# Eight of the 24 blocks of an adaLN weight: read and multiplied between later steps instead of in the prologue

**Trace summary.** One profiled execution on the slowest core, in us unless ns is written; L12 is line 12 of the kernel. 1 busy time (PEld: TensorE's weight loads), 2 busy tenths in 40 slices (PEclk: granted clock), 3 DMA queues, 4 the chain that ended last, 5 costly groups with the idle time before them and its releaser, 6 DMA issues.

```text
span 1434.5 us, 43687 instructions; the slowest of 8 cores (1404.8 to 1434.5 us)
## 1 busy us (share of the span) xinstructions
PE 1109.7 (77%) x16232; PEld 908.1 (63%) x16232; DVE 955.4 (67%) x1904; ACT 773.3 (54%) x1583; POOL 193.8 (14%) x323
## 2 busy tenths in 40 slices
PE   6894265655635468799889989988989989988976
PEld 6893154544522347577777777767767867876865
DVE  0010144556452388889988888988888988988764
ACT  1000011212322486878778787778678777867452
POOL 0001013244310002120020111102002102001000
PEclk9996585665658689799999999999999999998978
DMA  9989823895414645156665665556665664663654
GB/s 230 196 202 161 165 69 47 124 125 104 119 31 146 203 122 186 56 168 200 202 199 183 191 206 184 192 156 207 193 185 179 207 207 131 218 220 107 194 161 170
DMA packets 134827, 234.81 MB, mean 164 GB/s; under 512 B 43002, under 2 KB 44347, under 8 KB 134060
## 3 DMA queue, kind: packets, MB, share of 16 engines
q1 hardware_dynamic: 130720, 210.68, 48.2%
q0 software_dynamic: 1152, 18.12, 10.2%
q10 hardware_dynamic: 2748, 3.21, 0.9%
HBM read 236.37 MB, written 31.85 MB: 187 GB/s over the span
## 4 chain that ended last, share of the span: by engine, by line
PE 55%; DVE 17%; issue 10%; DMA 7%; ACT 7%; SPq 2%; DVEq 1%; POOL 0%; ACTq 0%; POOLq 0%
PE pv L196 35%; PE pa L196 19%; DMA sb_stg<-wblk 3%; DVE sb_acc L188 2%; DVE sb_nd L178 2%; SPq L1610 2%; ACT sb_junk L205 1%; DMA sb_wf<-w_ada 1%; ACT L205 1%; DVE sb_gt L188 1%; DMA sb_XY<-n 1%; DMA sb_wr<-wblk 1%; PE pa L1790 1%; ACT sb_NN L205 1%; DVE sb_mg L178 1%
## 5 line engine op out<-in xcount | busy, mean ns | idle before, releaser
L196 PE MATMUL pv<-sb_hTp,sb_wr 128*128 128x256 bf16 x1584 | 202.9, 285 | 5.9 <-ACT sb_hTp L205 2.0
L196 PE MATMUL pa<-sb_hTp,sb_wr 128*128 128x256 bf16 x1552 | 193.0, 282 | 3.0 <-DMA sb_wr<-wblk 1.4
L196 PEld LDWEIGHTS pv<-sb_hTp,sb_wr 128*128 128x128 bf16 x1584 | 154.9, 102 | 38.8 <-issue 12.4
L196 PEld LDWEIGHTS pa<-sb_hTp,sb_wr 128*128 128x128 bf16 x1552 | 152.5, 101 | 31.1 <-issue 6.8
L205 ACT ACT_TABLE_LOAD x78 | 100.1, 1283 | 40.6 <-PE pa L196 12.3
L188 DVE SCALAR_TENSOR_TENSOR sb_acc<-sb_QKr,sb_pconv,sb_acc 128x256 f32<-128x256 f32 x192 | 103.9, 582 | 11.8 <-ACT sb_acc L205 1.8
L196 PE MATMUL pv<-sb_sT,sb_wf 128*128 128x17 f32 x384 | 82.4, 375 | 5.8 <-DMA sb_wf<-w_ada 5.1
L196 PEld LDWEIGHTS pv<-sb_sT,sb_wf 128*128 128x128 f32 x384 | 82.3, 333 | 6.0 <-issue 6.0
L205 ACT ACTIVATE sb_NN<-pa 128x512 bf16<-128x512 f32 (+1 forms) x102 | 53.8, 542 | 37.5 <-PE pa L196 36.6
L178 DVE TENSOR_TENSOR sb_TT<-sb_TT,pv 128x256 bf16<-128x256 bf16 x128 | 53.9, 421 | 23.4 <-DVE sb_TT L178 4.0
L196 PE MATMUL pv<-sb_wr,sb_mg 128*128 128x256 bf16 x512 | 60.1, 277 | 6.5 <-DVE sb_mg L178 6.3
(11 more groups left out here) (570 smaller groups left out, 2867.4 us busy)
## 6 DMA issues: line engine op xcount, KB each, us to landing
sb_wr<-wblk SPq DMA_DIRECT2D x272, 512.0 KB, 4.7
wblk<-wblk_in POOLq DMA_DIRECT2D x34, 512.0 KB, 13.2
sb_stg<-wblk SPq DMA_DIRECT2D x34, 512.0 KB, 8.4
sb_wf<-w_ada SPq DMA_DIRECT2D x24, 512.0 KB, 9.9
sb_xh<-xall SPq DMA_DIRECT2D x16, 512.0 KB, 6.7
sb_xp<-xall SPq DMA_DIRECT2D x16, 512.0 KB, 5.1
y<-sb_xp SPq DMA_DIRECT2D x16, 512.0 KB, 3.2
sb_HsR<-S SPq DMA_DIRECT2D x8, 256.0 KB, 17.4
```

The lines of the kernel that those rows point to most:

```text
L196: return pe.matmul(out, lhsT=lhsT, rhs=rhs, start=start, stop=stop, skip_group_check=True)
```

**Timings so far.**

| | us |
|---|---|
| median of 3 runs | 1428.42 |
| lowest, highest | 1424.63, 1462.32 |
| the profiled execution | 1435.53 |
| its span, slowest core (core 6) | 1434.5 |
| spans of the 8 cores | 1404.8 to 1434.5 |

**Computes.**

```python
def mixer_layer(x, c, shift0, S0, conv0, C0, n0, m0, ...):
    ada_shift, ada_scale, ada_gate = jnp.split(jax.nn.silu(c) @ w_ada + b_ada, 3, axis=-1)
    h = rmsnorm(x, g_norm) * (1.0 + ada_scale[:, None]) + ada_shift[:, None]
    p = h @ w_in                                   # 1024 -> 6800 columns
    ...                                            # token shift, rwkv7_mix, conv, mlstm_chunkwise
    merged = jax.nn.sigmoid(gl_a) * (out_a @ w_up_a) + jax.nn.sigmoid(gl_b) * (out_b @ w_up_b)
    x = x + ada_gate[:, None] * (merged @ w_out)
```

**Change tried.** The blocks 16 to 23 (the gate's) leave the prologue. Two new kinds of items stand in the samples' order: `gs` n, in which SyncE reads block 16 + n into the fifth ring tile, and `ga` n, in which TensorE multiplies it (16 f32 matmuls of a 128 x 128 block with 17 columns) into a PSUM ring slot and VectorE adds the bias. The last one also spreads the gate over the tokens, now in the fifth ring tile. The casts are tied to earlier blocks. The item `gates` moves from before the convolution to after `r5` of the third head pair. The prompt's `states` item may stand later in its list.

```diff
@@ -30,7 +30,7 @@
 CASTS = [(1, 2, 0), (7, 2, 0), (3, 2, 1), (9, 2, 1), (5, 2, 2), (11, 2, 2), (0, 1, 2), (29, 2, 3), (31, 2, 3)] + [(b, 2, 4) for b in range(13, 21, 2)]
 CASTS += [(b, 2, 5) for b in (33, 35, 21, 23, 25, 27)] + [(NBLK, 1, 5)] + [(b, 2, 6) for b in range(37, 69, 2)]
 
-GATES = ((2, 1), (5, 2), (8, 3), (11, 4), (14, 5), (17, 6), (19, 7), (21, 8), (22, 9))
+GATES = ((1, 1), (3, 2), (5, 3), (7, 4), (9, 5), (11, 6), (12, 7), (14, 8), (15, 9))
 NF = 5
 
 
@@ -303,7 +303,7 @@
     k.SETS = [s]
     k.twb, k.Vt, k.bon = sb("f_tw", (128, 128)), sb("Vt", (128, 512), MX), sb("bon", (128, 8))
     k.Hs_in, k.H0s, k.Hn, k.Ho = sb("Hs_in", (128, 16, 64)), sb("H0s", (128, 16, 64)), sb("Hn", (128, 16, 64)), sb("Ho", (128, 16, 64))
-    k.GTx = k.Ho[:].rearrange("p s j -> p (s j)").rearrange("p (k t) -> p k t", t=128)
+    k.GTx = k.wf[4][:].rearrange("p (k t) -> p k t", t=128)
     k.st8, k.st8b = sb("st8", (128, 8, 4)), sb("st8b", (128, 8, 4))
     k.g8 = {n: sb("g_" + n, (8, 128)) for n in ("sp", "Bn", "a", "M", "t")}
     k.G4, k.negM, k.m0T, k.dec8 = sb("G4", (8, 4, 128)), sb("negM", (8, 128)), sb("m0T", (8, 16)), sb("dec8", (8, 16))
@@ -371,7 +371,7 @@
     halves = [t[:, 512 * i:512 * i + 512] for t in v for i in range(2)]
     k.QA = Ring(nc, "prompt_act", [a[0][:], a[1][:], halves[0]])
     k.QV = Ring(nc, "prompt_dve", halves[1:])
-    k.ada = [v[1][:, 0:512], v[1][:, 512:1024], v[2][:, 0:512]]
+    k.ada = [v[1][:, 0:512], v[1][:, 512:1024]]
 
 
 def sl_(e):
@@ -404,14 +404,13 @@
         i = mm(pe, pb[:, kk * 17:(kk + 1) * 17], k.csig[:, kk * 128:(kk + 1) * 128], k.ident[0:17, 0:17])
     i.then_inc(RV.full, 1)
     pe.wait_ge(k.RV.free, 1)
-    for blk in range(24):
+    for blk in range(16):
         pe.wait_ge(*m.at(f"wf{blk % NF}", blk))
         ws = k.wf[blk % NF][:].rearrange("p (k n) -> p k n", n=128)
         for kk in range(8):
             i = mm(pe, k.ada[blk // 8][:, blk % 8 * 17:blk % 8 * 17 + 17], ws[:, kk, :], k.sT[:, kk, :], start=kk == 0, stop=kk == 7)
         i.then_inc(*m.put("ada", blk))
-        if blk == 15:
-            pe_head(k)
+    pe_head(k)
 
 
 def pe_head(k):
@@ -427,6 +426,16 @@
         i.then_inc(RA.full, 1)
 
 
+def pe_S_ga(k, n):
+    pe, m, RV = k.pe, k.m, k.RV
+    pe.wait_ge(*m.at("wf4", 16 + n))
+    pb = RV.fill(pe, "ga", n)[:, 0, 0:17]
+    ws = k.wf[4][:].rearrange("p (k n) -> p k n", n=128)
+    for kk in range(8):
+        i = mm(pe, pb, ws[:, kk, :], k.sT[:, kk, :], start=kk == 0, stop=kk == 7)
+    i.then_inc(RV.full, 1)
+
+
 def pe_S_gates(k):
 
     pe, m, RV = k.pe, k.m, k.RV
@@ -475,7 +484,7 @@
     pe, m, RA, RV = k.pe, k.m, k.RA, k.RV
     pe.wait_ge(*m.at("hT", 0))
     pe_proj_fm(k, ((1, 7), (3, 9), (5, 11), (0,)), 13, "PSb")
-    pe.wait_ge(*m.at("gT"))
+    pe.wait_ge(*m.at("init"))
     pe.wait_ge(*m.at("sh0"))
     pb = RV.fill(pe)
     for c in range(13):
@@ -1061,6 +1070,15 @@
     tt(v, k.A_T[:], k.A_T[:], k.gT.unsqueeze(2).to_broadcast([128, 8, 17]), ALU.mult).then_inc(*V.put("init"))
 
 
+def dve_S_ga(k, n):
+    v, V, RV = k.nc.vector, k.V, k.RV
+    pb = RV.take(v)[:, 0, 0:17]
+    ts(v, k.GT[:, n, :], pb, k.bgT[:, n:n + 1], None, ALU.add).then_inc(*V.frees(RV))
+    if n == 7:
+        v.wait_ge(*V.last)
+        cp(v, k.GTx.rearrange("p k (s t) -> p k s t", t=8), k.GT[:, :, 1:17].unsqueeze(3).to_broadcast([128, 8, 16, 8])).then_inc(*V.put("gT"))
+
+
 def dve_S_gates(k):
     v, V, RV = k.nc.vector, k.V, k.RV
     two = lambda t: t[:].rearrange("p (b c) -> p b c", b=2)
@@ -1081,10 +1099,6 @@
     tt(v, hv, hv, Ab, ALU.mult).then_inc(*V.put())
     v.wait_ge(*V.last)
     tt(v, hT[:].rearrange("p k (s t) -> p k s t", t=8), hv, Bb, ALU.add).then_inc(*V.put("hT", 0))
-    v.wait_ge(*m.at("ada", 23))
-    tt(v, k.GT[:], k.ada[2][:, 0:136].rearrange("p (k s) -> p k s", s=17), k.bgT.unsqueeze(2).to_broadcast([128, 8, 17]), ALU.add).then_inc(*V.put())
-    v.wait_ge(*V.last)
-    cp(v, k.GTx.rearrange("p k (s t) -> p k s t", t=8), k.GT[:, :, 1:17].unsqueeze(3).to_broadcast([128, 8, 16, 8])).then_inc(*V.put("gT"))
 
 
 def dve_S_sh(k):
@@ -1590,12 +1604,19 @@
     sp.dma_start(out=k.cs["ident"][:], in_=k.cd["ident"]).then_inc(*m.dma("consts"))
     sp.dma_start(out=k.pfeat[:], in_=k.pf).then_inc(*m.dma("consts"))
     sp.dma_start(out=k.pgate[:], in_=k.pg).then_inc(*m.dma("consts"))
-    for blk in range(24):
+    for blk in range(16):
         if blk >= NF:
             sp.wait_ge(*m.at("ada", blk - NF))
         sp.dma_start(out=k.wf[blk % NF][:], in_=k.w_ada[blk]).then_inc(*m.dma(f"wf{blk % NF}", blk))
     sp.wait_ge(*m.at("csig"))
     sp.dma_start(out=k.XY[0:16, 0:SHIFT_W], in_=k.shift0).then_inc(*m.dma('sh0'))
+
+
+def sp_S_ga(k, n):
+    sp, m = k.nc.sync, k.m
+    if n:
+        sp.wait_ge(*k.RV.filled("ga", n - 1))
+    sp.dma_start(out=k.wf[4][:], in_=k.w_ada[16 + n]).then_inc(*m.dma("wf4", 16 + n))
 
 
 def sp_S_state(k, what, hp):
@@ -1628,7 +1649,7 @@
 def sp_S_begin(k):
     sp, m = k.nc.sync, k.m
     sp_pieces(k, 2)
-    sp.wait_ge(*m.at('ada', 23))
+    sp.wait_ge(*m.at('ada', 15))
     sp_S_state(k, "S", 0)
     sp_pieces(k, 4)
     sp.wait_ge(*m.at('hT', 0))
@@ -1677,6 +1698,8 @@
             sp_pieces(k, 10)
         elif name == "shl":
             sp_S_shl(k)
+        elif name == "gs":
+            sp_S_ga(k, *at)
         elif name == "cvs":
             sp_S_cvs(k, *at)
         elif name == "g4":
@@ -1697,7 +1720,7 @@
 
 def sample_order():
 
-    order = [("sh",), ("vt",), ("r1", 0), ("shl",), ("gates",)]
+    order = [("sh",), ("vt",), ("r1", 0), ("shl",)]
     rw, ml = [], []
     for hp in range(4):
         rw += [("r1", hp)] if hp else []
@@ -1707,7 +1730,14 @@
     rw, ml = rw + [("rend",)], ml + [("mend",)]
     order += [("cv",), ("qk",), ("tap", 0), ("tap", 1), ("cvs", 0), ("tap", 2), ("cvs", 1), ("tap", 3), ("cvs", 2), ("cs",), ("tm", 1), ("tm", 2), ("tm", 3), ("if",), ("g4",)]
     both = sorted([((i + 0.5) / len(rw), 0, it) for i, it in enumerate(rw)] + [((i + 0.5) / len(ml), 1, it) for i, it in enumerate(ml)])
-    return order + [it for _, _, it in both]
+    order += [it for _, _, it in both]
+    loads = [("g4",), ("r5", 0), ("r7", 0), ("r10", 0, 0), ("r3", 1), ("r5", 1), ("r7", 1), ("r10", 1, 0)]
+    for n, it in enumerate(loads):
+        order.insert(order.index(it) + 1, ("gs", n))
+    for n, it in enumerate(loads[1:] + [("r3", 2)]):
+        order.insert(order.index(it), ("ga", n))
+    order.insert(order.index(("r5", 2)) + 1, ("gates",))
+    return order
 
 
 
@@ -1746,7 +1776,7 @@
     order = []
     for s in range(-2, NS + 1):
         order += section_stages(s)
-    last = order.index(("Y", 4 * NS - 1))
+    last = max(order.index(("Y", 4 * NS - 1)), order.index(("mu", NS - 1, 1)))
     return order[:last + 1] + [("states",)] + order[last + 1:]
...
```

More of the change, by code:

```diff
@@ L3021, in pe_program @@
     pe_prologue(k)
-    sample = {"gates": pe_S_gates, "sh": pe_S_sh, "vt": pe_S_vt, "shl": pe_S_shl, "r1": pe_S_r1, "r2": pe_S_r2, "r3": pe_S_r3, "r4": pe_S_r4, "r5": pe_S_r5, "r6": pe_S_r6, "r7": pe_S_r7, "r8": pe_S_r8, "r9": pe_S_r9, "r10": pe_S_r10, "r11": pe_S_r11, "r12": pe_S_r12, "tm": pe_S_tm, "qk": pe_S_qk, "cv": pe_S_cv, "cvs": pe_S_cvs, "if": pe_S_if, "g4": pe_S_g4, "m1": pe_S_m1, "m2": pe_S_m2, "m3": pe_S_m3, "m4": pe_S_m4, "m5": pe_S_m5, "m6": pe_S_m6, "m7": pe_S_m7, "m8": pe_S_m8}
+    sample = {"ga": pe_S_ga, "gates": pe_S_gates, "sh": pe_S_sh, "vt": pe_S_vt, "shl": pe_S_shl, "r1": pe_S_r1, "r2": pe_S_r2, "r3": pe_S_r3, "r4": pe_S_r4, "r5": pe_S_r5, "r6": pe_S_r6, "r7": pe_S_r7, "r8": pe_S_r8, "r9": pe_S_r9, "r10": pe_S_r10, "r11": pe_S_r11, "r12": pe_S_r12, "tm": pe_S_tm, "qk": pe_S_qk, "cv": pe_S_cv, "cvs": pe_S_cvs, "if": pe_S_if, "g4": pe_S_g4, "m1": pe_S_m1, "m2": pe_S_m2, "m3": pe_S_m3, "m4": pe_S_m4, "m5": pe_S_m5, "m6": pe_S_m6, "m7": pe_S_m7, "m8": pe_S_m8}
     for name, *at in k.sorder:
@@ L3058, in dve_program @@
     dve_head(k)
-    sample = {"gates": dve_S_gates, "sh": dve_S_sh, "shl": dve_S_shl, "rend": dve_S_rend, "r1": dve_S_r1, "r2": dve_S_r2, "r3": dve_S_r3, "r3b": dve_S_r3b, "r4": dve_S_r4, "r5": dve_S_r5, "r6": dve_S_r6, "r7": dve_S_r7, "r8": dve_S_r8, "r11": dve_S_r11, "r12": dve_S_r12, "cv": dve_S_cv, "qk": dve_S_qk, "cvs": dve_S_cvs, "tap": dve_S_tap, "cs": dve_S_cs, "if": dve_S_if, "g4": dve_S_g4, "mend": dve_S_mend, "m1": dve_S_m1, "m2": dve_S_m2, "m3": dve_S_m3, "m4": dve_S_m4, "m5": dve_S_m5, "m6": dve_S_m6, "m7": dve_S_m7, "m8": dve_S_m8}
+    sample = {"ga": dve_S_ga, "gates": dve_S_gates, "sh": dve_S_sh, "shl": dve_S_shl, "rend": dve_S_rend, "r1": dve_S_r1, "r2": dve_S_r2, "r3": dve_S_r3, "r3b": dve_S_r3b, "r4": dve_S_r4, "r5": dve_S_r5, "r6": dve_S_r6, "r7": dve_S_r7, "r8": dve_S_r8, "r11": dve_S_r11, "r12": dve_S_r12, "cv": dve_S_cv, "qk": dve_S_qk, "cvs": dve_S_cvs, "tap": dve_S_tap, "cs": dve_S_cs, "if": dve_S_if, "g4": dve_S_g4, "mend": dve_S_mend, "m1": dve_S_m1, "m2": dve_S_m2, "m3": dve_S_m3, "m4": dve_S_m4, "m5": dve_S_m5, "m6": dve_S_m6, "m7": dve_S_m7, "m8": dve_S_m8}
```

**Predicted.** The prediction took the kernel as bound by its transfers until about 170 us and by TensorE after the samples. Gain 26 us (22 + 4) against cost 30 us (17 + 13) gave 4 us slower, 1432 us; range 1410 to 1452.

**After the run.** New time over old: 1.0117, so slower.

| | before | changed |
|---|---|---|
| median, us | 1427.2 | 1442.53 |
| lowest, highest, us | 1424.63, 1462.32 | 1438.58, 1449.26 |
| ratio to before, 95% interval | | 1.0117 [1.0085, 1.015] |
| spans of the 8 cores, us | 1404.8 to 1434.5 | 1421.2 to 1437.5 |

A forecast was written before the change was run, and what follows sets the result against it.

The forecast's parts named there:

- Blocks leave the prologue: In the prologue, eight of 24 w_ada reads, 4.2 MB at 186 GB/s, leave the transfer-bound stretch: about 22 us gained.
- the gate transposes' 4 us: Two gate transposes of about 2 us each leave a busy place before the samples' steps: 4 us more gained.
- Half of the multiplications on the chain, 17 us: In the samples' steps, eight blocks cost TensorE 27 to 42 us; half lands on the chain: 17 us lost.
- The stall of 13 us: In the samples' steps, the third block's read stands behind C and n loads in the sync queue: near 13 us lost.
- Everything after the samples only moves along: After the samples the kernel is bound by TensorE and only moves with the earlier parts.
- The way to the faster side: In the samples' steps, TensorE's idle time swallows most blocks and the queue drains before the third: 26 us less about 10, 1412 us.

**Why the prediction was right in direction and wrong in its terms.**

The prediction was 1432 us, 4 us slower, from a gain of 26 us and a cost of 30. It measured 1442.5 us: a gain of about 20 us and a cost of about 35. That 30 lies near 35 is luck: of its two terms one was twice too large and the other half the size.

**The main cause.** The changed kernel is slower because the eight late blocks of `w_ada` are read while the DMA engines are full. GpSimd's casts of the projection weights (six within some 17 us, 1 MB read and 0.5 MB written each), the next pair's states and the late block share the engines, which are 100% busy from 220 to 250 us, and TensorE, in order, sits idle for 35.4 us in sum before late blocks (mean over the cores). With the casts of the first two head pairs moved to the third and fourth and the late reads left as they were, this idle time fell to 0.9 us, and the first three pairs fell from 185.9 to 153.4 us; the whole kernel took 1428.2 us, 14 less, because the moved casts cost 17.8 us in the fourth pair. With the late reads left out and the multiplications kept, the kernel took 1415.7 us, 26.8 less.

**Blocks leave the prologue: right, but 22 us was too much.** The step was 4.2 MB at the 186 GB/s of the prologue. With no late reads and only one of the eight multiplications the kernel took 1407.7 us, about 20 us less than before, and the gate transposes' 4 us are part of that. The end of the wait for the weight piece moved by 14.6 us on the mean of the cores (166.7 to 152.1), not 22. The bytes went; the rate did not hold. From 100 to 150 us the changed kernel's slowest core moved 151 and 118 GB/s, against 183 and 136 before. Why the rate fell was not tried. The 4 us for the transposes fit: the steps begin 19.7 us earlier, 5.1 more than the piece.

**Half of the multiplications on the chain, 17 us: the term was too large.** With the multiplications but no late reads the kernel took 1415.7 us, and with seven of the eight multiplications left out as well 1407.7: 8 us for seven that keep TensorE busy for some 22. Some may stand where TensorE waits for VectorE anyway. The price was too high as well: the step took the prologue's 3.4 us for the price at full clock and divided it by the mean granted clock, 0.64, to get 5.3 us. In the steps a block takes 3.4 to 3.6 us at a granted clock of 0.50 (1.2 GHz) and 1.96 us at 1.00 (2.4 GHz), on every core. So 3.4 us is the price at the lower level, though the profile shows a granted clock of 1.00 for the prologue; why the two do not fit there is not shown.

**The stall of 13 us: right in kind, wrong in cause, place and size.** It was placed at the third block alone, because its read comes behind the C and n loads in the sync queue, and the other reads were said to have room. The reads cost 26.8 us beside the multiplications (1442.5 - 1415.7) and 28 us beside a quarter of them (1435.7 - 1407.7). The third block did wait, about 7 us on five of the eight cores, but the second waited most, 15.4 us in the mean and up to 27 us, and the sixth and seventh waited too. And the queue was not the cause: with two reads put ahead of the state load the kernel took 1442.3 us, and with all eight on ScalarE's queue 1446.9 us. The step took the time for which the queue is held as that queue's own; it is held because the engines are full: with the casts out of the way the same C load held the queue for 1.31 us instead of 14.50. The row that said so was at hand: 87% busy engines from 250 to 300 us before the change. The prediction used it only for the width of its range.

**"Everything after the samples only moves along": right, within the scatter.** From the fourth pair to the samples' tail 64.5 us became 65.2, and the gain of the kernel without late reads and with one multiplication (about 20 us) came through to the end. The part behind took 987 to 994 us in all the profiled kernels, in no order that the edits explain.

**The way to the faster side (1412 us, the queue drains in time)** did not come about for the same reason. It is near what the multiplications without late reads give, 1415.7 us.

What stays open: whether the DMA engines themselves or the memory behind them set the pace in the full stretch was not separated; they moved 129 GB/s at a share of 1.00 there and 179 GB/s at 1.02 in the prologue. Moving the casts shortened the first three pairs by 12.6 us in the kernel before too, where no late read waits. And with the casts away the changed kernel still needs 153.4 us for them, 14.8 more than the kernel before with the same casts moved, of which less than 1 us is a wait for a block. Multiplications that no longer fall into other waits would explain this; it was not shown.

**What to carry to other kernels.**

Before a read is moved into a later phase, sum what all queues move there in the stretch between its issue and its use: at the share of 1.00 seen here the reads landed late in every place and in either queue that was tried, and the row before the change (0.87 over 50 us) was the warning. Moving bytes out of one full stretch pays (20 us here) only if they go to one that is not full; the transfers that have slack, here the casts, must be moved with them, and must not fill the next stretch in turn (17.8 of the 32.5 us came back in the fourth pair). Matmuls put between the steps of a chain that already waits cost about a third of their length here (8 of 22 us). The price of a block is taken from rows at the granted clock of the place where it will stand.

**What was not expected of the hardware.**

A VectorE operation on 128 x 16 elements took 10.07 us in the changed kernel while GpSimd ran operations of 3.61 us without a gap beside it. The next one of the same size, after GpSimd's last, took 0.17 us; it reads one input from PSUM (`pv`). Timeline, VectorE and GpSimd:

```profile
300.53 10.07 DVE L178 TENSOR_TENSOR sb_nd<-sb_n0T,sb_decsel 128x16 f32<-128x16 f32 x1
303.37 3.61 POOL L178 TENSOR_TENSOR sb_mb<-sb_KBt,sb_k_rowms 128x2048 bf16<-128x2048 bf16 x1
306.94 3.61 POOL L178 TENSOR_TENSOR sb_mkk<-sb_KBt,sb_k_rowms 128x2048 bf16<-128x2048 bf16 x1
310.70 0.17 DVE L178 TENSOR_TENSOR sb_XY<-sb_nd,pv 128x16 f32<-128x16 f32 x1
```

The Trainium skill, "SBUF — State Buffer", section "SBUF: two separate sides", says that VectorE with two SBUF inputs and GpSimd share a port pair that one of them holds for a whole instruction while the other is blocked. The rows agree with a block; that it lasts over several of GpSimd's instructions in a row is what the 10.07 us add. It need not: in the fourth pair of the same core the same operation started at 408.32 us beside one of these GpSimd operations (405.52 to 409.13) and was done in 0.86 us, at its end. What decides between the two is not shown. The long form is in both kernels (7.33 to 9.38 us in the first three pairs of core 0 before), and a late multiplication may hide in such a gap.
